# The context stream of the second block moved between the experts' matmuls of the first, its weights in two 1 MB buffers

**Profiler page.** How to read it: one execution, slowest core, us unless ns; L and a number is a source line. 1 busy time by engine, 2 the same in 40 slices (tenths; PEclk the granted TensorE clock), 3 DMA queues, 4 the chain that set the end, 5 groups by cost and what they waited for, 6 DMA issues and landing times.

```text
span 1310.2 us, 11987 instructions
## 1 busy us (share of the span) xinstructions
PE 1181.6 (90%) x4999; PEld 683.9 (52%) x4999; DVE 306.2 (23%) x689; ACT 211.6 (16%) x400; POOL 17.9 (1%) x37
## 2 busy tenths in 40 slices
PE   6999999999998888887878878899999999989998
PEld 5846637887753333333333333366545654448857
DVE  3330127212450110010001100024122151243241
ACT  1212022003231110111001110120110240011140
POOL 3100000000000000000000000000000000000000
PEclk9999979999899999999999999999999999989979
DMA  9973466333376999999999999980100324201300
GB/s 299 254 258 128 151 252 239 104 110 112 132 313 279 429 426 429 426 429 427 428 429 427 428 427 427 419 296 1 62 1 1 128 75 183 86 17 57 129 1 33
DMA packets 66457, 302.94 MB, mean 231 GB/s; under 512 B 6174, under 2 KB 9058, under 8 KB 53858
## 3 DMA queue, kind: packets, MB, share of 16 engines
q1 hardware_dynamic: 64896, 299.98, 57.5%
q0 software_dynamic: 1200, 1.39, 1.1%
q10 hardware_dynamic: 306, 0.77, 0.2%
HBM read 301.09 MB, written 1.05 MB: 231 GB/s over the span
## 4 chain that ended last, share of the span: by engine, by line
PE 83%; issue 7%; ACT 4%; DVE 4%; DMA 1%; DVEq 0%; ACTq 0%; SPq 0%
PE bank L496 80%; PE bank L499 3%; ACT ar L1145 2%; DMA ring<-in_w_in_dram 1%; ACT ring L1145 1%; DVE ar L1409 1%; DVE sm L1632 1%; DVE ring L1409 0%; DVE rs L1433 0%; DVE ar L1417 0%; ACT ring L1244 0%; ACT L1244 0%; ACT H L1145 0%; DVE sm L1413 0%; DVE sm L1534 0%
## 5 line engine op out<-in xcount | busy, mean ns | idle before, releaser
L496 PE MATMUL bank<-ring,ar 128*64 128x512 f32 (+2 forms) x1688 | 373.8, 581 | 82.2 <-issue 75.7
L496 PEld LDWEIGHTS bank<-ring,ar 128*64 128x64 f32 (+1 forms) x1688 | 142.9, 138 | 293.2 <-issue 285.7
L496 PE MATMUL bank<-H,ring 128*128 128x256 f32 (+1 forms) x872 | 241.9, 438 | 7.3 <-DMA ring<-in_w_in_dram 3.6
L1145 ACT ACTIVATE ar<-bank 128x512 f32<-128x512 f32 (+3 forms) x172 | 98.0, 586 | 816.1 <-PE bank L496 765.4
L496 PEld LDWEIGHTS bank<-H,ring 128*128 128x128 f32 x872 | 166.4, 191 | 80.6 <-issue 58.4
L496 PE MATMUL bank<-ring,H 128*128 128x512 f32 (+1 forms) x512 | 178.2, 509 | 3.9 <-DVE H L1413 3.9
L496 PE MATMUL bank<-ar,ring 128*128 128x256 f32 (+1 forms) x512 | 140.9, 437 | 3.3 <-DVE ar L1609 1.3
L496 PEld LDWEIGHTS bank<-ring,H 128*128 128x128 f32 x512 | 98.7, 194 | 81.3 <-issue 73.3
L496 PEld LDWEIGHTS bank<-ar,ring 128*128 128x128 f32 x512 | 98.2, 193 | 45.3 <-issue 32.2
L1744 DVE COPY ar<-bank 128x512 f32 x32 | 22.1, 692 | 374.4 <-PE bank L499 374.4
L499 PE MATMUL bank<-c,ar 128*128 128x128 f32 (+1 forms) x440 | 66.6, 289 | 14.7 <-DMA ar<-in_x_dram 8.8
(11 more groups left out here) (187 smaller groups left out, 492.9 us busy)
## 6 DMA issues: line engine op xcount, KB each, us to landing
ring<-in_w_gate_dram SPq DMA_DIRECT2D x32, 2048.0 KB, 17.3
ring<-in_w_up_dram SPq DMA_DIRECT2D x32, 2048.0 KB, 21.8
ring<-in_w_down_dram SPq DMA_DIRECT2D x32, 2048.0 KB, 21.0
ring<-in_w_in_dram SPq DMA_DIRECT2D x16, 2048.0 KB, 18.0
ring<-in_w_mod_dram SPq DMA_DIRECT2D x12, 2048.0 KB, 8.0
ring<-in_w_out_dram SPq DMA_DIRECT2D x6, 2048.0 KB, 7.9
ring<-in_w_kv_x_dram SPq DMA_DIRECT2D x4, 2048.0 KB, 14.5
ring<-in_w_q_x_dram SPq DMA_DIRECT2D x2, 2048.0 KB, 10.6
```

The costliest lines, as they stand in the source:

```text
L496: last[0] = pe.matmul(o, lhsT, rhs, start=start, stop=stop)
L1145: act.activation(dst, src, func, **kw).then_inc(a_drained, 1)
```

**Old kernel.**

| | us |
|---|---|
| median of 3 runs | 1319.12 |
| lowest and highest | 1309.93, 1322.32 |
| the profiled execution's own time | 1311.99 |
| its span | 1310.2 |
| TensorE matmuls busy | 1181.6 (90%) |
| VectorE busy | 306.2 (23%) |
| ScalarE busy | 211.6 (16%) |
| read from HBM | 301.09 MB |

**Reference program.**

```python
def second_block(x, c, ctx, c_ctx, w_mod, b_mod, norm_g, w_in, ...):
    xc = ctx
    for l in range(2):
        x, xc = _layer(x, xc, c, c_ctx, ..., ctx_out=(l < 1))
    return x

def _layer(x, xc, c, c_ctx, ..., ctx_out):
    shift, scale, gate = split(silu(c) @ w_mod + b_mod)
    shift_c, scale_c, gate_c = split(silu(c_ctx) @ w_mod + b_mod)
    h = rmsnorm(x, norm_g) * (1 + scale) + shift
    hc = rmsnorm(xc, norm_g) * (1 + scale_c) + shift_c
    parts = split_cols(h @ w_in)            # w_in: 1024 x 2816
    if ctx_out: parts_c = split_cols(hc @ w_in)
    else:       kc_raw, vc_raw = split(hc @ w_in[:, 256:512])
    # x attends to the keys and values of the context and its own, 4 heads of 64, 2 key heads, rope
    # three local branches: Fourier, convolution of 3, pooling; each 256 channels
    out = concat([o_f, o_att, o_c, o_p]) @ w_out
    x_new = x + gate * out
    if ctx_out:                             # the same branches for xc, attention to itself alone
        xc = xc + gate_c * (concat([oc_f, oc_att, oc_c, oc_p]) @ w_out)
    return x_new, xc
```

**Modification.** The context stream of the second block's layer 0, and its output, become a generator of short steps. `plan_context` gives each of the 64 holes between the experts' groups (two for an expert) a few steps. A step is four or eight of the context's matmuls, mostly 256 columns wide. Its weights come as 1 MB pieces of 256 columns into two buffers beside the ring, which shrinks from six slots to five; so the context reads w_in and w_out of layer 0 again, apart from x. Banks 5 to 7 belong to it during the experts, with counters of their own. The context's norm, keys and values of layer 1 are done around the end of the experts. The second block's layers then hold x alone, with two 256-column tiles packed in one bank, heads turned in pairs, and the scores set between the projections.

```diff
-SLOTS = 6
+SLOTS = 5
...
+def plan_context():
...
+    for h in range(2 * NE):
+        here, ended = 0, []
+        while todo and 2 * NE * given < total * (h + 1):
...
+def place_in_banks():
...
+        if who in ("ca", "cv"):
+            b, cx = 5 + cx % 3, cx + 1
+        else:
+            b, at = at % (5 if first <= n < LAST_OF_EXPERTS else 8), at + 1
...
+    for name, half, c0, last in (("q", 0, 0, "cxq"), ("kv", 1, 256, "cxk"), ("za", 0, 512, "cxza"),
...
+            pieces = [(0, rows(w_in2[0], c0, W2))]
+        context_loads.append((f"cx_{name}", half, pieces, last))
+    for i in range(4):
+        context_loads.append((f"cx_w{i}", i % 2, [(0, rows(t["w_out_2"][0], W2 * i, W2))], f"cxw{i}"))
...
+            for name, pieces, release in experts + after[:2]:
+                context_loads_up_to(INDEX[occupant[place[name]]])
                 load(name, pieces, release)
+            context_loads_up_to(None)
...
+            def context():
...
+                def to_channels_(name, w, src, order=range(KT)):
+                    b = group(name)
+                    for m in range(2):
+                        for i, k in enumerate(order):
+                            mm(b[:, m * S:m * S + S], w[:, k, m * P:m * P + P], src[:, k], i == 0, i == KT - 1)
+                            if i % 4 == 3:
+                                if (m, i) == (1, KT - 1):
+                                    filled(name)
+                                yield
...
                 gate_up(e)
                 if e:
                     turn_down(e - 1)
+                for _ in range(HOLES[2 * e][0]):
+                    next(context_steps)
                 turn_gate_up(e)
+                for _ in range(HOLES[2 * e + 1][0]):
+                    next(context_steps)
                 down(e)
...
+                emptied(pe, "cxHk1" if L == 0 else f"{L}Hk")
+                scores(0, 0)
+                in_channels("b", slot(f"{L}in2"), 2)
+                scores(0, 1)
...
```

More of the change, by code:

```diff
@@ L99 @@
 for L in range(2):
[L100 to L123, removed]
+    ORDER += [("0ss", "a"), ("cxk1", "a")] if L == 0 else [("1ss", "a")]
+    ORDER += [(f"{L}qkv0", "a"), (f"{L}qkv1", "a"), (f"{L}za", "a"), (f"{L}uf", "a"), (f"{L}zc", "a")]
@@ L124 @@
+    ORDER += [(f"{L}wf", "v"), (f"{L}xo", "v")] + [(f"{L}out{j}", "v") for j in range(3)]
+    ORDER += ([("fin0", "a"), ("fin1", "a")] if L == 1 else []) + [(f"{L}out3", "v")]
 ORDER += [("fin2", "a"), ("fin3", "a")]
 INDEX = {name: n for n, (name, _) in enumerate(ORDER)}
+def place_in_banks():
+    bank, before, last, at, cx = {}, {}, {}, 0, 0
+    first = INDEX["GU0"]
+    for n, (name, who) in enumerate(ORDER):
+        if who in ("ca", "cv"):
+            b, cx = 5 + cx % 3, cx + 1
+        else:
+            b, at = at % (5 if first <= n < LAST_OF_EXPERTS else 8), at + 1
+        bank[name], before[name] = b, last.get(b)
+        last[b] = name
+    return bank, before
@@ L814, in gate_up @@
+            context_steps = context()
             def gate_up(e):
@@ L856, in _ @@
                     turn_down(e - 1)
+                for _ in range(HOLES[2 * e][0]):
+                    next(context_steps)
                 turn_gate_up(e)
+                for _ in range(HOLES[2 * e + 1][0]):
+                    next(context_steps)
                 down(e)
-            pe.wait_ge(ctx_ready, 1)
-            weights(pe, "0in0")
-            qkv_columns(0, 1, 0, False)
+            b = group("c1ss")
+            for k in range(KT):
+                if k % 2 == 0:
+                    pe.wait_ge(c1_sq, k // 2 + 1)
+                mm(b[:, 0:S], ones, H[:, 1, k], k == 0, k == KT - 1)
+            filled()
             turn_down(NE - 1)
@@ L967, in _ @@
-                if L == 0:
-                    qkv_columns(L, 1, 1, False)
-                    norm_sum("0ss", H[:, 0])
-                    weights(pe, "0in1")
-                    tokens2("uf", slot("0in1")[:, :, 256:512], (1,))
-                    qkv_columns(L, 0, 0, True)
-                    qkv_columns(L, 0, 1, False)
-                else:
-                    norm_sum("1ss", H, 2)
-                    for r in range(2):
-                        qkv_columns(L, r, 0, True)
-                        qkv_columns(L, r, 1, False)
@@ new lines, in in_channels, with in_tokens @@
+                    filled()
+                def in_tokens(name, w):
+                    b = group(f"{L}{name}")
+                    for tt in range(TT):
+                        for k in range(KT):
+                            mm(b[:, tt * W2:tt * W2 + W2], H[:, 0, k, tt * P:tt * P + P], w[:, k, :],
+                               k == 0, k == KT - 1)
+                    filled()
+                if L == 0:
+                    for _ in range(3):
+                        next(context_steps)
@@ new lines, in _ @@
+                norm_sum(f"{L}ss", H[:, 0])
+                if L == 0:
+                    next(context_steps)
+                weights(pe, f"{L}in0")
+                w = slot(f"{L}in0")
+                for tt in range(TT):
+                    b = group(f"{L}qkv{tt}")
+                    for k in range(KT):
+                        if tt == 0:
+                            tile_ready(f"{L}ss", k)
+                        mm(b[:, :], H[:, 0, k, tt * P:tt * P + P], w[:, k, :], k == 0, k == KT - 1)
+                    filled()
@@ new lines, in _ @@
+                weights(pe, f"{L}in1")
+                in_channels("za", slot(f"{L}in1"))
+                in_tokens("uf", slot(f"{L}in1")[:, :, 256:512])
+                weights(pe, f"{L}in4")
+                in_channels("zc", slot(f"{L}in4"))
+                pe.wait_ge(rope_ready, L + 1)
+                b = group(f"{L}H")
+                for q in range(2):
+                    for tt in range(TT):
+                        turn(b[:, q * S + tt * P:q * S + tt * P + P], qkv[:, tt, q * P:q * P + P])
@@ new lines, in _ @@
+                filled()
+                b = group(f"{L}Hk")
+                for tt in range(TT):
+                    turn(b[:, tt * P:tt * P + P], qkv[:, tt, 2 * P:3 * P])
+                filled()
+                if L == 0:
+                    pe.wait_ge(k1_ready, 1)
+                    b = group("cxHk1")
+                    for tt in range(TT):
+                        turn(b[:, tt * P:tt * P + P], cxk1b[:, tt, :])
+                    filled()
+                in_tokens("up", slot(f"{L}in4")[:, :, 256:512])
@@ new lines, in _, with scores @@
+                weights(pe, f"{L}in5")
+                in_channels("zp", slot(f"{L}in5", KT, 256))
+                weights(pe, f"{L}in2")
+                in_channels("zf", slot(f"{L}in2"))
+                def scores(q, tt):
+                    n = 4 * q + 2 * tt
+                    b = [group(f"{L}xS{n}"), group(f"{L}xS{n + 1}")]
+                    for v in range(2):
+                        c = slice(64 * v, 64 * v + 64)
+                        mm(b[v][:, :], qT[c, q, tt * P:tt * P + P], kp[c, L, :])
+                    filled(f"{L}xS{n}", f"{L}xS{n + 1}")
@@ L1123, in _ @@
-            emptied(pe, "1out7")
+                pe.wait_ge(pn_ready, 4 + 8 * L + 4)
+                turn_weights(0)
+                emptied(pe, f"{L}B1")
+                b = group(f"{L}yf")
+                for i in range(2):
+                    mm(b[:, i * S:i * S + S], cc[:, CD0:CD0 + P], B2[:, i, 0:S], True, False)
+                    mm(b[:, i * S:i * S + S], cc[:, CD0 + P:CD0 + 2 * P], B2[:, i, S:2 * S], False, True)
+                filled()
+                emptied(pe, f"{L}dT")
+                b = group(f"{L}pl")
@@ new lines, in _ @@
+                for i in range(2):
+                    mm(b[:, i * S:i * S + S], pwb[:, L, i, :], dT2[:, i])
+                filled()
+                pe.wait_ge(pn_ready, 4 + 8 * L + 8)
+                turn_weights(4)
+                emptied(pe, f"{L}yf")
+                b = group(f"{L}wf")
+                for i in range(2):
+                    for k in range(2):
+                        mm(b[:, i * S:i * S + S], wf[:, k, i * P:i * P + P], yf2[:, k], k == 0, k == 1)
+                filled()
@@ new lines, in _ @@
+                emptied(pe, f"{L}xP7")
+                b = group(f"{L}xo")
+                for v in range(2):
+                    for m in range(4):
+                        for j in range(2):
+                            vals = vc[:, L, m, v * 64:v * 64 + 64] if m < 2 else \
+                                qkv[:, m - 2, 384 + v * 64:384 + v * 64 + 64]
+                            mm(b[j * 64:j * 64 + 64, v * S:v * S + S], vals, pT[:, 2 * v + j, m, :], m == 0, m == 3)
+                filled()
@@ new lines, in _ @@
+                for j in range(4):
+                    if j % 2 == 0:
+                        weights(pe, f"{L}wout{j // 2}")
+                        w = slot(f"{L}wout{j // 2}")
+                    if L == 1 and j == 3:
+                        turn_result(0)
```

(261 more changed lines are left out.)

732 lines of the change are left out of this document (425 added, 307 removed), and 5 rows, old and new, of the table CX_UNITS.

**Estimate beforehand.** The prediction took DMA to bound the experts' stage and TensorE the part after it. Work leaving the tail (-58 us), experts ending later (+47) and 5 us taken back made about -16 us, or 1303 us, range 1280 to 1333.

**Effect.** Faster: a run takes 5.3% less time than it did.

The changed kernel takes 1246.63 us (median; 1240.31 to 1248.25), the kernel before 1315.4 us in the same comparison: a ratio of 0.9466, with a 95% interval of 0.9404 to 0.9527. It is 5.3% faster, where about 1% was forecast.

The account below looks back on a forecast made before the run.

Parts of the forecast that it names:

- the DMA is full beside a TensorE with 77 us idle, and the reverse behind the experts: Experts' stage: DMA share 1.00 to 1.02, TensorE idle some 77 us; after about 870 us TensorE busy, DMA mostly idle.
- the moved work is about 60 us: Context matmuls: fifteen groups of sixteen at 0.220 us each plus some 70 smaller; some 58 us leave the tail.
- TensorE had room for the work among the experts: Experts' stage: the moved matmuls, about 60 us, fit between the experts, in some 77 us of idle TensorE.
- the second reading delays the experts by 43 us: Experts' stage: of 18.6 MB of context weights read again, about 14 MB at an estimated 320 GB/s delay the experts.
- the sum: Whole kernel: 58 us leave the tail, experts end some 47 us later, net -11 us before another 5 us taken back.
- strongest case for a slower kernel: Experts' stage: far slower short rows, or loads waiting on context steps, end experts 75 us later; kernel about 1332 us.
- the missing slot costs 5 us: Experts' stage: one ring slot fewer costs about 2.1 MB of lead, 5 us.
- scores between the projections, packed banks and fewer turns give back 5 us: Second block's layers: these three take back another 5 us of what is lost to the softmax and the heads.
- The sign: Whole kernel: a gain of about 16 us; chances: faster by over 1% 0.47, within 1% 0.31, slower by over 1% 0.22.

**Why the prediction failed in its size.**

**Main cause.** The kernel is 5.3% faster because the context's matmuls left a stage where every matmul lengthens the kernel for one where TensorE waited for expert weights. With all of the context put back in one piece behind the experts, and nothing else undone, the kernel took 1331.62 us instead of 1246.63. Experts and context then took 609.9 us (471.6 and 138.4) against 526.6 us, and the layers of x behind them 314 us either way.

**That the DMA is full beside a TensorE with 77 us idle, and the reverse behind the experts: right.** From the first expert's first matmul to the end of the last expert TensorE was idle for 80.6 us in the experts' stage before and 24.6 us after, with the DMA share 0.99 in both. Behind the experts, before the change, TensorE was busy for 427.4 of 444.4 us with a DMA share of 0.19.

**That the moved work is about 60 us: wrong, and this is the step that failed.** The prediction counted fifteen groups of sixteen matmuls in the code and priced each at 0.220 us, the busy time of a row divided by its number of instructions. But the trace has two instructions for each float32 matmul of the code: a group of sixteen shows as x32 and takes 7.1 us, not 3.5. The moved work was 112.7 us where it arrived; 130.7 us of busy time left the last stage, where 58 were forecast. Fifteen such groups alone are 106 us. That TensorE had room for the work among the experts fell with it: 112.7 us do not fit into 80.6 us of idle time. With all of the context's matmuls but without its loads the stage took 499.0 us, 29.1 us more than before the change, where the forecast had the matmuls at nothing.

The true cost would have shown from the rows beside the code: `out` of layer 0 is 8 groups of 8 matmuls, 64 in all, and its row in the trace said x128 and 55.2 us. The page "FP8 and Floating Point Precision" of the Trainium skill, section TensorE Precision Notes, says that a true FP32 matmul takes four passes through the array. An estimate from it for a group of sixteen with 256 columns, if a pass takes a column in each cycle of the full clock, is 16 x 4 x 256 / 2.4 GHz = 6.8 us; the trace agrees, with 7.1 us.

**That the second reading delays the experts by 43 us: nearly right, but the experts ended later than forecast.** They ended 66.9 us later, where the sum had 47 (its terms, 14 MB at an estimated 320 GB/s and 5 us, make 48.8). The 66.9 us are 10.2 us of a later start, 4.9 us for the missing slot, 45.7 us for the second reading and 6.1 us where both limits meet. The 45.7 us are the stage with all loads but 54 us less TensorE work (520.5 us) less the stage of the kernel before with five slots (474.8 us); it moved 15.8 MB more, that is 347 GB/s for the added pieces. The forecast had a lower rate and fewer bytes, two errors that nearly cancel. Its strongest case for a slower kernel had the experts end 75 us later, which is nearer to what came, but neither of its two causes did: the added pieces were not far slower, and the DMA share stayed at 0.99. The context's loads taken away, the stage was still 499.0 us, with TensorE busy for 495.0 of them. So the stage stands near two limits at once, about 520 us for transfers and some 497 us for TensorE, and takes 526.6 us under both.

**That the missing slot costs 5 us: right in the stage, not seen in the whole time.** With five slots instead of six and nothing else changed, the kernel before took 4.9 us more in the experts' stage (474.8 against 469.9 us, one execution each), for 2.1 MB more in it. Its whole time was 1316.68 us, a ratio of 0.9979 with 1.0010 as the upper bound; but at a granted clock of 0.976 and 0.977 its six runs took 1315.49 to 1320.57 us, and the two of the kernel before 1311.78 and 1309.74.

**The later start, which the prediction did not have.** The changed kernel begins the experts 10.2 us later. The missing slot is not the reason: with five slots the kernel before began within 1 us of the same time. Variants with the same work ahead of them began at 399.1, 402.0, 405.1 and 405.5 us, with a granted clock from 200 to 300 us of 0.98, 0.95, 0.93 and 0.93, and the changed kernel at 406.1 us with 0.91. So up to 7 of the 10 us go with the granted clock of the execution. What the remaining 3 us are stays open.

**That scores between the projections, packed banks and fewer turns give back 5 us: not shown.** No run took one of these three alone. What one run took apart is something that the sum did not name: with both score matmuls of a pair on the same 64 rows the last stage was 6.2 us longer, so their sharing of the array is worth that. Taken together, the separate streams do not pay by themselves. With the context in one piece behind the experts, the program from the first expert on took 923.9 us, against 914.3 us in the kernel before, though part of this is the context's own waiting there.

**The sign.** The forecast of a gain was a small difference of two terms, -58 and +47, and it was luck that it held: with the delay as measured, 66.9 us, and the work still at 58, the sum would have been +8.9 us, or a kernel 3.9 us slower with the 5 us given back. With both as measured it is -130.6 + 66.9 = -63.7 us, the whole difference of the spans.

**What to carry to other kernels.**

Independent work belongs where the engine it needs waits for another one; there a stage costs about the longer of its two limits. Here moving 113 us of matmuls made the stage 57 us longer: 46 for weights read twice, 5 for the slot given up, 6 where the limits meet. Before a count from the code is multiplied by a mean from the trace, compare the counts: one group whose matmuls are known, beside the number of its instructions in the trace, shows whether an instruction of the code is one of the trace. When a stage sits near both limits, take each load away by itself; here transfers turned out to be the higher one by some 20 us. Without the second reading the stage was 27.6 us shorter, with half of the moved matmuls gone only 6.1 us, so the next gain would be a cheaper second reading and not fewer matmuls.

**What the runs showed of the hardware.**

Two matmuls with 64 rows of contraction, one on partitions 0 to 63 and the next on 64 to 127, each into its own bank, ran side by side: four instructions of 512 columns took 1.13 us, against 1.98 us with both on partitions 0 to 63. The page "TensorEngine Tiling (Array Packing)" of the Trainium skill, section Key Properties, says that different tiles can load weights and multiply in parallel; the trace agrees, with 9.0 against 15.8 us for all of them.

Weights in rows of 1 KB, mixed with the experts' large rows, lowered the rate only a little: in the experts' stage the mean went from 418 to 408 GB/s, where the kernel before with five slots kept 418. By fortieths of 430 to 930 us, the changed kernel's DMA:

```profile
GB/s 381 414 427 409 426 409 427 407 426 431 404 431 416 430 426 429 408 430 422 410 425 413 421 432 425 392 426 393 413 429 427 410 423 409 428 427 406 408 412 386
```

Of the forty, 35 stand over 404 GB/s. The added pieces by themselves come to 347 GB/s, from 15.8 MB and 45.7 us.
